# Finishing half of a norm one stage earlier, and moving one of its loads to another queue, in a hybrid encoder block

### What does this kernel compute?

```python
for l in range(DEPTH):                                   # DEPTH = 1, x: (16, 4096, 1024) float32
    mod = (silu(c) @ w_ada[l] + b_ada[l])[:, None, :]
    sh1, sc1, g1, sh2, sc2, g2 = jnp.split(mod, 6, axis=-1)
    h = x * (1.0 + sc1) + sh1
    proj = h @ w_in[l]                                   # q,f,i,g of A | q,k,v,forget of B | branch gates
    ya = hgrn2_mixer(...)                                # gated linear recurrence, 4 heads of 128
    yb = forgetting_attention(...)                       # causal attention with decay, 8 heads of 64
    merged = gate_a * (ya @ w_branch_a[l]) + gate_b * (yb @ w_branch_b[l])
    x = layer_norm(ALPHA * x + (1.0 + g1) * (merged @ w_out[l]), ln1_w[l], ln1_b[l])
    h = x * (1.0 + sc2) + sh2
    ffn = (silu(h @ w_ffn_gate[l]) * (h @ w_ffn_up[l])) @ w_ffn_down[l]      # inner width 2816
    x = layer_norm(ALPHA * x + (1.0 + g2) * ffn, ln2_w[l], ln2_b[l])
```

### What does the change do?

In the list of units of every tile but the last, row blocks 0 and 1 are normed, scaled, shifted and stored inside the second half of the down product (the `late` dictionary), where before only their `nrm2` stood there. Blocks 2 and 3 follow at the head of the merge, part 0 and part 1 and the store close together. For this `aff2` gets its weight and bias rows from two further places, the tiles `QA` and `VI`, which are free between the last chunk of the next tile's recurrence and the projections after it; they are loaded before the FFN units 18 and 19. `ldx` moves from SyncE's queue to GpSimd's, and stands 3 to 4 units earlier. The recurrence is spread over 19 units in place of 16.

```diff
--- before.py
+++ after.py
@@ -205,11 +205,9 @@
         m += [(k, i, q, dl) for k in ("BA", "BB") for q in (2, 3) for dl in (0, 1)]
         side = []
         if i:
-            side += [(0, ("aff2", i - 1, 0, 0)), (1, ("nrm2", i - 1, 2)), (1, ("aff2", i - 1, 1, 0)), (2, ("nrm2", i - 1, 3)),
-                     (2, ("aff2", i - 1, 2, 0)), (3, ("aff2", i - 1, 3, 0))]
-            side += [(3 + 2 * s4, u) for s4 in range(4) for u in (("aff2", i - 1, s4, 1), ("out", i - 1, s4))]
-            side += [(12, ("bcl", i, 0, "g1")), (12, ("bcl", i, 1, "ln1w"))]
-            side += [(14 + 3 * s4, ("ldx", i, s4)) for s4 in range(4)]
+            side += [(0, ("bcl", i, 0, "g1")), (0, ("nrm2", i - 1, 2)), (1, ("aff2", i - 1, 2, 0)), (1, ("nrm2", i - 1, 3)),
+                     (2, ("aff2", i - 1, 2, 1)), (2, ("out", i - 1, 2)), (4, ("aff2", i - 1, 3, 0)), (5, ("aff2", i - 1, 3, 1)), (5, ("out", i - 1, 3))]
+            side += [(p, ("ldx", i, s4)) for s4, p in enumerate((10, 13, 17, 20))]
         if not last:
             side += [(1 + kc, ("ldxT", i + 1, kc)) for kc in range(8)]
             side += [(23, ("conv", i + 1, kc)) for kc in range(8)]
@@ -252,7 +250,7 @@
             L += pre
         if not last:
             n_rest = len(rest)
-            rf = spread(rest + f, recurrence_items(i + 1), 0, n_rest + 7)
+            rf = spread(rest + f, recurrence_items(i + 1), 0, n_rest + 10)
             k = rf.index(f[0])
             L += rf[:k]
             f = rf[k:]
@@ -263,7 +261,8 @@
         if i == 0:
             f = spread(f, [[(k, p)] for p in range(20, 24) for k in ("ada", "adb")], 8, 36)
         f.insert(f.index(("Fg", i, 17)), ("bcl", i, 0, "g2"))
-        f.insert(f.index(("Fg", i, 17)), ("bcl", i, 1, "ln2w"))
+        f.insert(f.index(("Fg", i, 18)), ("bcl", i, 3, "ln2w"))
+        f.insert(f.index(("Fg", i, 19)), ("bcl", i, 2, "ln2b"))
         d = []
         for nh in range(1 if last else 2):
             for r in ((0, 1), (2, 3)):
@@ -271,7 +270,6 @@
                 d += [("D", i, nh, g, s4) for s4 in r for g in (4, 5)]
         if last:
 
-            d.insert(2, ("bcl", i, 2, "ln2b"))
             for s4 in range(4):
                 d += [("D", i, 1, g, s4) for g in range(5)]
                 if s4:
@@ -279,9 +277,10 @@
                 d.append(("D", i, 1, 5, s4))
             L += f + d + [("nrm2", i, 3), ("aff2", i, 3, 0), ("aff2", i, 3, 1), ("out", i, 3)]
             break
-        d.insert(d.index(("D", i, 1, 5, 2)), ("nrm2", i, 0))
-        d.insert(d.index(("D", i, 1, 5, 3)), ("nrm2", i, 1))
-        d.append(("bcl", i, 0, "ln2b"))
+        k = d.index(("D", i, 1, 0, 2))
+        late = {3: [("nrm2", i, 0)], 5: [("aff2", i, 0, 0)], 6: [("aff2", i, 0, 1), ("out", i, 0), ("nrm2", i, 1)],
+                8: [("aff2", i, 1, 0)], 9: [("aff2", i, 1, 1), ("out", i, 1)]}
+        d = d[:k] + [x for n, u in enumerate(d[k:]) for x in late.get(n, []) + [u]]
         ahead = f + d
     return L
 
@@ -466,8 +465,8 @@
     slot_free = [[] for _ in range(NSLOT)]
     stage_free = [[] for _ in range(NSTG)]
     pt_free = [[] for _ in range(8)]
-    bc_free = [[], [], []]
-    bc_in = [None, None, None]
+    bc_free = [[], [], [], []]
+    bc_in = [None, None, None, None]
     pv = [None, None]
     dbank = [None] * 4
     last_cast = []
@@ -546,7 +545,8 @@
             T["x", i, s4] = tick("x%d" % s4, 16)
         elif k == "bcl":
             i, slot, what = a
-            u.free = bc_free[slot] if slot < 2 else [T["GBlast", i]]
+
+            u.free = bc_free[slot] + ([T["rO", min(i + 1, NTI - 1), 3]] if slot > 1 else [])
             bc_free[slot] = []
             if what in ("g1", "g2"):
                 u.free = u.free + [("mr%d_%d" % (what == "g2", r), 16) for r in range(4)]
@@ -593,7 +593,7 @@
                 u.war = T.get(("PVlast", i - 1))
                 u.done = tick("a_copy")
             elif kind == "I":
-                u.war = T.get(("rO", i - 1, 3))
+                u.war = [T.get(("rO", i - 1, 3)), T.get(("aff2", i - 2, 3, 0))]
                 u.done = tick("a_copy")
             else:
                 u.war = T.get(("BBlast", i - 1))
@@ -795,15 +795,14 @@
         elif k in ("aff1", "aff2"):
             i, s4, part = a
             u.pool = k == "aff1"
-            slot = 1 - part
-            if k == "aff2" and i == NTI - 1 and part:
-                slot = 2
+            slot = 1 - part if k == "aff1" else 3 - part
             u.bc = bc_in[slot]
             u.slot = slot
             u.wait = T[k, i, s4] if part else (T["T1pe", i] if k == "aff1" else T["nrm2", i, s4])
             u.done = tick("p_aff" if u.pool else "v_xaff")
             bc_free[slot] = [x for x in bc_free[slot] if x[0] != u.done[0]] + [u.done]
             T[k, i, s4] = u.done
+            T[k, i, s4, part] = u.done
         elif k == "out":
             i, s4 = a
             u.wait = T["aff2", i, s4]
@@ -1016,13 +1015,14 @@
     YB = v2(PT.bitcast(F32)[:])
     YB = [YB[:, h * 512:(h + 1) * 512] for h in range(4)]
     Gf = v2(G.bitcast(F32)[:])
-    hTf = v2(hT.bitcast(F32)[:])[:, 0:D]
+    QAf = v2(QA.bitcast(F32)[:])
+    VIf = v2(VI.bitcast(F32)[:])
 
     def block(t):
         return TMP[:, t, :] if t < NTMP else FB[:, t - NTMP, :]
 
     def bcv(slot):
-        return bc[:, slot, :] if slot < 2 else hTf
+        return bc[:, slot, :] if slot < 2 else QAf if slot == 2 else VIf
 
     def xst(kc):
         return FB[:, 3, :] if kc == 7 else Gf[:, 2048 + kc * 512:2048 + (kc + 1) * 512]
@@ -1279,7 +1279,7 @@
                     act.wait_ge(u.war, *u.stage)
                     e.copy(out=KT[:, i % NT, n, :], in_=ps[u.b][:, :]).then_inc(sem(u.done), 1)
                 elif kind == "I":
-                    act.wait_ge(u.war)
+                    act.wait_ge(*u.war)
                     e.copy(out=VI[:, n, :], in_=ps[u.b][:, :]).then_inc(sem(u.done), 1)
                 elif kind == "G":
                     act.wait_ge(T["KA", i, n])
@@ -1615,6 +1615,11 @@
                 i, s4, part = a
                 pool.wait_ge(u.bc, u.wait)
                 e.tensor_tensor(out=xres[:, s4, :], in0=xres[:, s4, :], in1=bcv(u.slot), op=ALU.add if part else ALU.mult).then_inc(sem(u.done), 1)
+            elif k == "ldx":
+                i, s4 = a
+                s, t = divmod(i, NT)
+                pool.wait_ge(u.free)
+                e.dma_start(out=xres[:, s4, :], in_=x_d[s, t * 512 + s4 * 128:t * 512 + (s4 + 1) * 128, :]).then_inc(sem(T["x", i, s4]), 16)
             elif k == "out":
                 i, s4 = a
                 s, t = divmod(i, NT)
@@ -1648,11 +1653,6 @@
                 s, t = divmod(i, NT)
                 sp.wait_ge(*u.free)
                 e.dma_start(out=xst(kc), in_=xT_d[s, kc * 128:(kc + 1) * 128, t * 512:(t + 1) * 512]).then_inc(sem(T["xT", i, kc]), 16)
-            elif k == "ldx":
-                i, s4 = a
-                s, t = divmod(i, NT)
-                sp.wait_ge(u.free)
-                e.dma_start(out=xres[:, s4, :], in_=x_d[s, t * 512 + s4 * 128:t * 512 + (s4 + 1) * 128, :]).then_inc(sem(T["x", i, s4]), 16)
             elif k == "bcl":
                 i, slot, what = a
                 sp.wait_ge(*u.free)
```

### What did one profiled run look like?

How to read it: one execution, slowest core, us unless ns; L and a number is a source line. 1 busy time by engine, 2 the same in 40 slices (tenths; PEclk the granted TensorE clock), 3 DMA queues, 4 the chain that set the end, 5 groups by cost and what they waited for, 6 DMA issues and landing times.

```text
span 4574.0 us, 88867 instructions; the slowest of 8 cores (4546.1 to 4574.0 us)
## 1 busy us (share of the span) xinstructions
PE 4380.9 (96%) x30236; PEld 2083.0 (46%) x30236; DVE 2194.4 (48%) x4002; ACT 2457.0 (54%) x4084; POOL 837.2 (18%) x959
## 2 busy tenths in 40 slices
PE   7798999999999999999999999999999999999987
PEld 3343444444444444444444444444444444444443
DVE  4364644545354453542646454453635436254254
ACT  4344453554656657578424345355465674857831
POOL 1021121302012030130121213030211302113020
PEclk8899999999999999999999999999999999999999
DMA  9989746355373553633646463644636346363253
GB/s 312 297 296 323 244 127 202 133 153 181 125 209 107 156 165 100 205 114 102 217 145 213 138 208 125 199 152 128 214 112 207 116 129 203 103 194 119 94 180 129
DMA packets 212131, 786.29 MB, mean 172 GB/s; under 512 B 24122, under 2 KB 24242, under 8 KB 200436
## 3 DMA queue, kind: packets, MB, share of 16 engines
q1 hardware_dynamic: 201716, 746.72, 51.6%
q0 software_dynamic: 9984, 33.89, 2.0%
HBM read 713.40 MB, written 67.13 MB: 171 GB/s over the span
## 4 chain that ended last, share of the span: by engine, by line
PE 86%; DMA 6%; ACT 2%; issue 2%; DVE 2%; SPq 1%; POOL 0%; DVEq 0%; ACTq 0%; POOLq 0%
PE ps L1201 25%; PE ps L1210 13%; PE ps L1055 13%; PE ps L1113 9%; PE ps L1110 7%; PE ps L1233 7%; PE ps L1220 6%; PE ps L1177 3%; DMA ring<-wts_s 3%; DMA V<-wts 2%; ACT PT L1344 1%; PE ps L1192 1%; DMA wts_s<-ring 1%; SPq L1650 0%; DMA y<-xres 0%
## 5 line engine op out<-in xcount | busy, mean ns | idle before, releaser
L1344 ACT ACTIVATE PT<-ps,nb 128x512 bf16<-128x512 f32 (+3 forms) x2304 | 1314.2, 655 | 443.5 <-PE ps L1220 439.4
L1201 PE MATMUL ps<-h2T,ring 128*128 128x512 bf16 x5632 | 1292.7, 381 | 20.1 <-ACT ring L1260 11.8
L1201 PEld LDWEIGHTS ps<-h2T,ring 128*128 128x128 bf16 x5632 | 525.9, 98 | 605.3 <-issue 40.1
L1210 PE MATMUL ps<-ring,G 128*128 128x512 bf16 x2816 | 648.6, 380 | 3.7 <-ACT ring L1260 3.2
L1524 DVE SCALAR_TENSOR_TENSOR TMP<-TMP,ps 128x512 f32<-128x512 f32 x352 | 242.1, 688 | 754.1 <-ACT TMP L1336 753.9
L1113 PE MATMUL ps<-hT,ring 128*128 128x512 bf16 x2048 | 480.5, 383 | 12.4 <-DVE TMP L1504 6.2
L1609 POOL TENSOR_SCALAR rstd<-mv 128x1 f32<-128x1 f32 x128 | 61.1, 477 | 2208.1 <-DVE mv L1511 2208.1
L1055 PE MATMUL ps<-hT,ring 128*128 128x512 bf16 x2048 | 456.9, 381 | 1.3 <-ACT ring L1260 1.2
L1233 PEld LDWEIGHTS ps<-V,PT 128*128 128x128 bf16 x8448 | 291.7, 97 | 231.5 <-issue 230.2
L1504 DVE TENSOR_TENSOR TMP<-ps,bc 128x512 f32<-128x512 f32 x256 | 174.6, 682 | 460.2 <-PE ps L1210 338.8
L1210 PEld LDWEIGHTS ps<-ring,G 128*128 128x128 bf16 x2816 | 260.6, 98 | 284.3 <-issue 7.8
(11 more groups left out here) (168 smaller groups left out, 4062.0 us busy)
## 6 DMA issues: line engine op xcount, KB each, us to landing
ring<-wts_s SPq DMA_DIRECT2D x960, 512.0 KB, 4.5
KT<-wts SPq DMA_DIRECT2D x32, 1024.0 KB, 20.3
V<-wts SPq DMA_DIRECT2D x32, 1024.0 KB, 20.9
wts_s<-ring SPq DMA_DIRECT2D x64, 512.0 KB, 20.9
xres<-x SPq DMA_DIRECT2D x64, 512.0 KB, 18.5
y<-xres POOLq DMA_DIRECT2D x64, 512.0 KB, 9.9
G<-xT SPq DMA_DIRECT2D x112, 256.0 KB, 9.7
bc<-modrow SPq DMA_DIRECT2D x32, 512.0 KB, 10.1
```

What stands on the lines that cost most here:

```text
L1201: last = e.matmul(ps[u.b][:, :], lhsT=w[:, kc, (fc % 2) * 128:(fc % 2 + 1) * 128], rhs=h2T[:, kc, :], start=kc == 0, stop=kc == 7)
L1210: last = e.matmul(ps[u.b][:, :], lhsT=G[:, fc, s4 * 128:(s4 + 1) * 128], rhs=w[:, fc - 4 * g, :], start=fc == 0, stop=fc == 21)
L1344: e.activation(out=PT[:, sl + x, q0:512], in_=ps[b][:, q0:512], func=AF.Exp, bias=nb[:, kt, 2 * hp + x:2 * hp + x + 1]).then_inc(sem(u.e[x ...
```

### How fast was the old version?

| what | value |
|---|---|
| time, median of 3 | 4576.22 us (4575.43 to 4581.81) |
| profiled execution, its own time | 4575.56 us |
| its span on the slowest core (core 6) | 4574.0 us (all cores: 4546.1 to 4574.0) |
| PE busy | 4380.9 us, 96% |
| VectorE busy | 2194.4 us, 48% |
| ScalarE busy | 2457.0 us, 54% |
| GpSimd busy | 837.2 us, 18% |
| transfers | 786.29 MB, mean 172 GB/s |
| chain that ended last | PE 86%, DMA 6%, ACT 2%, issue 2%, DVE 2% |

### Did it help?

The kernel now needs 1.8% more time.

The changed kernel takes 4661.5 us (median of 4), against 4579.02 us before: a ratio of 1.0177, with a 95% interval of 1.0153 to 1.0200. It is slower by about 80 us, where 21 us less was forecast.

What follows compares the result with a forecast made beforehand. TensorE was taken to bound the kernel, busy 884.8 of 900 us, so only idle time and clock could be won: 11 us at the merge, 3 of clock, 7 in the recurrence, about 21 us, from 4576 to 4555 us (4530 to 4580).

Steps and rivals of the forecast that it cites:

- about 14 us in the merge: At the merge: two thirds of 16.1 us of ring waits won back, about 11 us, and 3 us of clock.
- 7 us in the recurrence: Recurrence's end between first FFN units: 19 units give chunks more room; 13 us, taken as 7 for GpSimd's norm work.
- The step of the prediction that failed: At the merge: two stores and a bias row load fewer, x loads out of the ring's queue, win about 11 us.
- Fewer stores in the merge: At the merge: two of four stores leave the saturated stretch, part of the about 11 us won back.
- The rival named in the prediction: Down stage and attention: moved norm steps and wider recurrence cost TensorE 22 us, about 4587 us; slower by over 0.2%: 0.10.

Runs made afterwards that it cites:

- the second measurement: Changed kernel once more, `ldx` list places moved back on GpSimd's queue, instruction order unchanged: 4616.55 and 4643.78 us, against 4571.38 and 4572.23 us for the kernel before.

### Why was the prediction wrong?

The kernel became 1.8% slower (4579 to 4661.5 us), where 21 us less was forecast, as the sum of two gains: about 14 us in the merge, by fewer stores there and x loads that no longer stand in the ring's queue, and 7 us in the recurrence.

**The main cause.** The x loads now leave GpSimd's queue at the head of the merge, in a stretch where the transfer engines are saturated (share 0.99, 323 GB/s), beside the loads of the weights (the ring loads, which come from SyncE's queue), and TensorE waits for those. With the x loads alone put back on SyncE's queue, at their old times, the changed kernel took 4580 us, 1.0017 of the kernel before (0.9991 to 1.0043). TensorE's waits for ring loads, 57 to 70 us on the four slow cores of the changed kernel, fell to at most 8.6 us. So the x loads carry most of the loss: some 13 us stay without them, and at the upper end of that interval less than 30% of the loss. The two were not timed side by side, but each beside the kernel before.

**The time and the queue together.** The x loads were put early and late on both queues, everything else as in the changed kernel. Each ratio is to the kernel before on the same chip; the upper row is from one chip, the early loads on SyncE's queue and the last two times from another:

| x loads | on SyncE's queue | on GpSimd's queue |
|---|---|---|
| late (20 to 32 us into the merge on SyncE's, 21 to 35 us on GpSimd's) | 1.0017 (0.9991 to 1.0043) | about 1.006 (one execution, 4595.64 us) |
| early (15 to 21 us on SyncE's, 15 to 24 us on GpSimd's) | 1.0040 (1.0006 to 1.0074) | 1.0177 (1.0153 to 1.0200); once more, beside the early loads on SyncE's queue: 4616.55 and 4643.78 us, 1.010 and 1.016 |

Over the first cell, the early start costs 0.2% (the two intervals overlap), the queue 0.4%, and both together 0.8 to 1.6%. In the mildest execution that is little over the sum of the two, 0.6%; in the others it is far over. Where both early kernels ran side by side, the queue alone makes 4616.55 and 4643.78 us out of 4584.5 to 4597.3 us. What the early start adds on GpSimd's queue is known less well: counting also the longest of four cores in further executions, late loads took 0.4 to 0.9% more than the kernel before, early ones 0.5 to 1.6% in the second measurement, which overlap, and 1.8% in the first.

**The step of the prediction that failed** said that the change keeps the x loads and their waits out of the queue that feeds the ring, and counted that, with the two stores and a row load fewer, as a gain of 11 us, and nothing as a cost. It took a wait in the ring's queue for a cost (SyncE's queue waited 31.2 us in all for stores to land) and did not see what the place behind the ring loads did: these were themselves held until TensorE freed a slot, and this metered 2 MB of loads that nobody needs before the output product, to 22 to 35 us into the merge. On GpSimd's queue nothing stood before them but the last stores, and they left after 15 to 24 us. A queue of its own also makes them land sooner: with the x loads late in the merge, the medians of the cores were 7.8 to 10.9 us from GpSimd's queue and 9.5 to 17.9 us from SyncE's; with the x loads early, 10.9 to 14.0 and 12.7 to 17.6 us. The ring loads beside the early ones took 16.3 to 18.5 us on the four cores of the changed kernel that lost most, but on its other four cores 11.2 to 12.8 us, about what they took with the x loads early on SyncE's queue (8.1 to 12.7 us). So that the x loads take the ring's share is argued from these sizes; that moving them costs the time is measured. The Trainium skill, "DMA: Bandwidth & Descriptors", section "SWDGE vs HWDGE vs iDMA", says that software- and hardware-made descriptors feed different internal queues of a DMA engine, which serves them in turn. By that rule loads of a second queue gain at the cost of the first; the trace agrees on the gain, and on the cost only on the four cores named. No run here shows the turns themselves.

**The clock adds to it.** In core 7's merge TensorE waited 4.5 us before a branch product; in the 10 us from 1640 us it was busy 6.36 us at a granted clock of 0.83. Over the span the four cores that lost most were granted 0.981 to 0.983, the other four 0.986 or 0.987.

**Fewer stores in the merge** did take place: two of four leave around its start. It won nothing. With only the norm steps and their rows moved, the recurrence and the x loads as before, the kernel took 4581.0 to 4582.2 us, 1.0019 of the time before (0.9984 to 1.0054), and if anything some 13 us more than the usual 4567 us of the kernel before on that chip. The term of 14 us rested on the 16.1 us of ring waits of the slowest core; cores 0, 1 and 4 of the same execution had none. The mean of the eight cores was 4.3 us before and 4.7 us with the norm steps moved. Nor did these waits stand in the merge: the stretch of 10 us in which TensorE had lost 2.15 us, and on which the term rested, began at 1620 us on core 6, where the merge had ended at 1614.4 us. It waited in the output product:

```profile
1622.15 2.89 PE L1055 MATMUL ps<-ring,G 128*128 128x512 bf16 x8 [2.37 <-DMA ring<-wts_s]
```

A wait that seven of eight cores have in a smaller size or not at all is no store of time to win back, and the merge stayed saturated without the two stores (share 0.98 to 1.01 in the 40 us from 1585 us on core 1 of that kernel).

**The wider recurrence** was to win 7 us. With 16 in place of 19 units, and the x loads late on SyncE's queue in both, the times were 4581.0 to 4582.2 and 4577.3 to 4582.4 us: no difference. The old waits of the recurrence were replaced by others. In the changed kernel the attention's value product (L1233) waits 1.6 us for the masks in place of 8.7, but its score products (L1220) wait 8.9 and 8.4 us for VectorE and the chunk products (L1142) 6.4 us for ScalarE, waits of which the kernel before had 0.3 us or less. In the 80 us around the end of the recurrence (from 1680 us on core 7, from 1650 us on core 6 before) TensorE lost 3.09 us, and 3.08 us before.

**The rival named in the prediction**, norm steps before the freeing of PSUM banks and chunks among the exponentials, with 4587 us, had the side right and the main cause wrong: those two parts of the change together measure 1.0017 (0.9991 to 1.0043), some 13 us, where the rival had 22. With the norm steps moved and the recurrence left narrow, the attention's value product did wait 17.6 us for the exponentials and 12.7 us for the masks, where it had waited 13.1 and 8.7 us; in the changed kernel, with the wide recurrence, it waits 13.6 and 1.6 us.

**What stays open** is why, in the profiled execution, four cores lost 85 to 103 us against their own spans before and the other four only 33 to 43 us. In the changed kernel cores 2, 3, 6 and 7 had 57 to 68 us of waits in the branch product and spans of 4651 to 4663 us; cores 0, 1, 4 and 5 had 16 to 26 us and 4583 to 4609 us. In another execution of the same kernel the long ones were cores 0, 1, 6 and 7 (4640.6 to 4651.8 us): again neighbours went together, but other ones. By each core's own clock, from its span's start, cores 2 and 3 reached the first branch product of that merge within 0.4 us of each other and cores 6 and 7 within 3.7 us, but cores 0 and 1 11 us apart and cores 4 and 5 9 us. In the second measurement of this kernel only cores 2 and 3 were slow, and only they were close (0.9 us, the other pairs 8.5 to 13.8 us). From 23 us after its first branch product core 2, of a close pair, moved 302 and 330 GB/s at a full DMA share, and core 1, the later one of a distant pair, 406 and 417 GB/s:

```profile
1640.00:1645.00 5.00, 5.00 (x24) 2.12 (x22) 0.00 (x0) 1.79 (x3) 0.00 (x0) 1.00 0.99 302
1645.00:1650.00 5.00, 0.09 (x1) 0.00 (x0) 1.46 (x3) 4.22 (x6) 0.00 (x0) 1.00 1.00 330
```
```profile
1621.00:1626.00 5.00, 4.89 (x24) 2.07 (x23) 0.02 (x1) 1.67 (x4) 0.00 (x0) 1.00 1.03 406
1626.00:1631.00 5.00, 5.00 (x24) 2.29 (x25) 4.46 (x8) 4.09 (x6) 0.00 (x0) 1.00 1.03 417
```

(Windows of 5 us in the changed kernel, core 2 above, core 1 below.) Core 0, the earlier one of that distant pair, moved 262 and 351 GB/s at the same step and still lost little. The Trainium skill, "HBM Reference", section "Specifications (TRN2)", has the two cores of a pair share the bandwidth of one memory domain, about 425 GB/s for a core alone and about 358 for each of two. The trace fits that in kind for cores 1 and 2 (417 and 302 GB/s), less so for core 0; that neighbouring cores are the pairs is taken for granted here. Two cores that reach the merge together would then wait for each other's transfers, and stay together because both wait. That is argued from three close pairs in two executions. Against it stands that in the kernel before cores 6 and 7 were also close (0.4 us), and core 6 had 16.1 us of ring waits but core 7 only 2.3. Nothing here shifted one core against its neighbour, so it is not shown.

### What carries over to other kernels?

A load that waits in line behind others may be paced by that line. Before it is moved to a queue where nothing stands before it, ask when it will start then, and what critical transfer it will meet in a saturated stretch: 2 MB of loads that were not urgent cost 1.0 to 1.8% here, and the same move with the loads held back until TensorE had come so far cost about 0.6% (one execution). Read DMA waits on all cores, not on the slowest alone, before counting them as time to be won.

### What did the runs show of the hardware that was not expected?

Loads of one size (512 KB), issued at about the same points of the merge, landed sooner from GpSimd's queue than from SyncE's: 7.8 to 10.9 against 9.5 to 17.9 us late in it (medians of the eight cores), 10.9 to 14.0 against 12.7 to 17.6 us early in it. A DMA share of about 1.0 stood for 302 GB/s on one core and 406 GB/s on another, at the same step of the same program: the share says that the engines were occupied, not what they moved.
